# Sharing the first contraction steps of two weight chunks among four PSUM banks in a two-block network kernel

## What was changed

A new function `joint` takes two chunks at once and opens their four banks. Steps 0 to 2 run for both chunks in turn (step 0 of the first, step 0 of the second, step 1 of the first, ...); then the first chunk's steps 3 to 7 follow, and then the second's. Both chunks are waited for ahead of the first matmul. The slot of the first chunk is given free when its own last bank is closed. `joint` replaces `wide` for the first two chunks of the first projection (`in_a.cq`), of the even mixer (`even.qa`) and of each FFN (`a` and `g` of the first pair of tiles).

```diff
+SHARED = 3
...
+            def index_of(b):
+
+                return max(n for n, entry in enumerate(tiles) if entry[3] is b)
...
+            def joint(stages, xs, ready, lag=None):
+
+                work = []
+                for stage, keys, owner in stages:
+                    m, ws = chunk(stage)
+                    work.append((m, ws, [bank(key, owner) for key in keys]))
+                    tile_chunk[-2:] = [m, m]
+
+                def step(ws, bs, k):
+                    pe.wait_ge(xl_ready, SPLIT_AT[ready] + k + 1)
+                    for t, b in enumerate(bs):
+                        mm = three(b[:, :], ws, slice(t * P, (t + 1) * P), xs, k, slice(0, S), k == 0, k == KT - 1)
+                        if k == KT - 1:
+                            done(mm)
+
+                for k in range(SHARED):
+                    for _, ws, bs in work:
+                        step(ws, bs, k)
+                for m, ws, bs in work:
+                    for k in range(SHARED, KT):
+                        step(ws, bs, k)
+                    released[m] = (filled, index_of(bs[-1]) + 1)
+                    if lag is not None:
+                        ada_sums(lag)
...
             warm(5)
-            for c in range(2):
-                m, ws = chunk("in_a.cq")
-                wide([("cq", 2 * c + t) for t in range(2)], "act", ws, xa, KT, "x_a")
-                chunk_done(m)
-                ada_sums(1)
+            joint([("in_a.cq", [("cq", 2 * c + t) for t in range(2)], "act") for c in range(2)], xa, "x_a", 1)
...
-            for name in ("qa", "fa"):
-                project("even." + name, 2, "act", "x_even", xe, lag=1)
+            joint([("even.qa", [("even.qa", 2 * c + t) for t in range(2)], "act") for c in range(2)], xe, "x_even", 1)
+            project("even.fa", 2, "act", "x_even", xe, lag=1)
...
             def ffn(l):
                 for part, (lo, hi) in enumerate(FFN_PARTS):
-                    for t in range(lo, hi, 2):
+                    if part == 0:
+                        joint([(f"ffn{l}." + g, [("f" + g, l, i) for i in range(2)], owner)
+                               for g, owner in (("a", "act"), ("g", "dve"))], xf, f"x_ffn{l}", 1 if l == 0 else None)
+                    for t in range(2 if part == 0 else lo, hi, 2):
```

## What the kernel has to compute

```python
def first_block(...):
    ...
        hn = rms_norm(h, norm_pre[i])
        if i % 2 == 0:
            proj = hn @ w_in_a[j]            # 1024 -> 384 + 256 + 32 + 256 + 1024
...
def even_mixer(h, w_in, lb, norm_g, w_out):
    p = jnp.matmul(h, w_in).astype(jnp.float32)   # 1024 -> 3584, qa first, then fa, ia
...
def conv_glu_ffn(h, w_in, conv_w, conv_b, w_out):
    u = jnp.matmul(h, w_in)                        # 1024 -> 2 * 2816
    a, g = jnp.split(u, 2, axis=-1)
    a = causal_dwconv(a, conv_w, conv_b)
    return jnp.matmul(jax.nn.gelu(a) * g, w_out)
...
def second_block(...):
    for layer in range(DEPTH):
        h = modulate(x, norm_mix_g[layer], sh_m, sc_m)
        y = even_mixer(h, ...) if layer % 2 == 0 else odd_mixer(h, ...)
        x = x + g_m * y
        h = modulate(x, norm_ffn_g[layer], sh_f, sc_f)
        x = x + g_f * conv_glu_ffn(h, ...)
```

## Where the time went without the edit

| | |
|---|---|
| time, median of 3 (lowest, highest) | 2096.71 us (2095.12, 2099.38) |
| the profiled execution, its own time | 2094.21 us |
| span of its profile | 2092.4 us |
| granted TensorE clock, mean | 0.987 |
| TensorE matmul busy | 2004.0 us (96%) |
| weight load, VectorE, ScalarE, GpSimd busy | 75%, 49%, 37%, 38% |
| chain that ended last: TensorE, VectorE, ScalarE, GpSimd | 72%, 11%, 7%, 7% |
| TensorE idle behind `wl` (L2179), matmuls of L528 | 18.6 us in 24 waits |

### Profiler output for the unedited kernel

How to read it: one execution, slowest core, us unless ns; L and a number is a source line. 1 busy time by engine, 2 the same in 40 slices (tenths; PEclk the granted TensorE clock), 3 DMA queues, 4 the chain that set the end, 5 groups by cost and what they waited for, 6 DMA issues and landing times.

```text
span 2092.4 us, 24209 instructions
## 1 busy us (share of the span) xinstructions
PE 2004.0 (96%) x10094; PEld 1563.5 (75%) x10094; DVE 1023.0 (49%) x1504; ACT 776.1 (37%) x1194; POOL 800.7 (38%) x333
## 2 busy tenths in 40 slices
PE   6899999899999999998899999998999999999998
PEld 5676667588766589976678888885976777788776
DVE  5323576654477658834565745666501342221223
ACT  3332663423464331164233212323356433222331
POOL 3333463243554163212333443443423334344342
PEclk8999999999999999999999999999999999999999
DMA  5323102156501243111434354342211123223221
GB/s 184 94 69 91 61 1 92 57 166 202 175 8 58 84 161 101 61 61 61 141 111 151 127 176 141 106 142 90 92 61 41 48 74 101 86 93 104 93 63 66
DMA packets 202733, 203.61 MB, mean 97 GB/s; under 512 B 11871, under 2 KB 199523, under 8 KB 202624
## 3 DMA queue, kind: packets, MB, share of 16 engines
q1 hardware_dynamic: 200953, 200.90, 30.0%
q0 software_dynamic: 656, 1.01, 0.3%
q10 hardware_dynamic: 1015, 0.16, 0.0%
HBM read 199.10 MB, written 2.10 MB: 96 GB/s over the span
## 4 chain that ended last, share of the span: by engine, by line
PE 72%; DVE 11%; ACT 7%; POOL 7%; issue 2%; DMA 1%; SPq 0%; DVEq 0%; ACTq 0%
PE bank L528 41%; PE bank L1069 14%; POOL wl L2179 6%; ACT wh L1284 3%; PE bank L735 2%; PE bank L469 2%; DVE conv L2074 1%; PE bank L759 1%; DVE conv L2076 1%; PE bank L892 1%; DVE acc L1680 1%; PE bank L784 1%; DVE conv L2072 1%; PE bank L1131 1%; PE bank L1141 1%
## 5 line engine op out<-in xcount | busy, mean ns | idle before, releaser
L2179 POOL TENSOR_TENSOR wl<-ring,wh 128x2048 fp32r<-128x2048 f32 (+3 forms) x150 | 655.3, 4369 | 996.5 <-ACT wh L1284 996.5
L1284 ACT ACTIVATE wh<-ring 128x2048 fp32r<-128x2048 f32 (+3 forms) x150 | 265.2, 1769 | 234.0 <-PE bank L1069 129.9
L1680 DVE SCALAR_TENSOR_TENSOR acc<-ring,cs,acc 128x256 f32<-128x256 f32 x336 | 282.2, 840 | 12.0
L528 PE MATMUL bank<-xfh,wh 128*128 128x512 f32 x704 | 277.0, 394 | 11.1 <-POOL wl L2179 8.7
L528 PE MATMUL bank<-xfh,wl 128*128 128x512 f32 x704 | 274.2, 389 | 0.0
L528 PE MATMUL bank<-xfl,wh 128*128 128x512 f32 x704 | 274.2, 389 | 0.0
L528 PEld LDWEIGHTS bank<-xfh,wh 128*128 128x128 f32 x704 | 132.1, 188 | 46.1 <-POOL wl L2179 17.2
L528 PEld LDWEIGHTS bank<-xfh,wl 128*128 128x128 f32 x704 | 132.2, 188 | 27.9
L528 PEld LDWEIGHTS bank<-xfl,wh 128*128 128x128 f32 x704 | 132.2, 188 | 26.5
L1069 PE MATMUL bank<-hsph,wh 128*128 128x512 f32 x352 | 138.1, 392 | 2.1 <-POOL wl L2179 2.0
L1069 PE MATMUL bank<-hsph,wl 128*128 128x512 f32 x352 | 137.1, 389 | 0.0
(11 more groups left out here) (389 smaller groups left out, 4198.6 us busy)
## 6 DMA issues: line engine op xcount, KB each, us to landing
ring<-in_ada_w SPq DMA_DIRECT2D x48, 1024.0 KB, 5.3
ring<-in_ffn_w_in SPq DMA_DIRECT2D x44, 1024.0 KB, 5.2
ring<-in_w_in_b SPq DMA_DIRECT2D x14, 1024.0 KB, 5.4
ring<-in_even_w_in SPq DMA_DIRECT2D x14, 1024.0 KB, 5.1
ring<-in_ffn_w_out SPq DMA_DIRECT2D x16, 768.0 KB, 4.3
ring<-in_odd_w_in SPq DMA_DIRECT2D x12, 1024.0 KB, 5.3
ring<-in_ffn_w_out SPq DMA_DIRECT2D x16, 640.0 KB, 4.3
ring<-in_w_out SPq DMA_DIRECT2D x8, 1024.0 KB, 5.2
```

What stands on the lines that cost most here:

```text
L528: mm = eng.matmul(o, l_, r_, start=(first and i == 0), stop=(last and i == 2))
L1284: eng.activation(wh[:, m % SPLIT, 0:w], ring[:, n % RING, 0:w], ACT.Copy).then_inc(wh_ready, 1)
L1680: ins = eng.scalar_tensor_tensor(out=s, in0=w[:, k, :], scalar=cs[:, k:k + 1], in1=s, op0=ALU.mult, op1=ALU.add)
L2179: eng.tensor_tensor(wl[:, m % SPLIT, 0:w], ring[:, n % RING, 0:w], wh[:, m % SPLIT, 0:w].bitcast(F32), ALU.subtract).then_inc(wl_ready, 1)
```

## Timing with the edit

The kernel now needs 0.88% more time.

| | before | after |
|---|---|---|
| time, median (lowest to highest) | 2098.05 us (2095.12 to 2100.09) | 2116.84 us (2115.99 to 2118.69) |
| ratio, 95% interval | | 1.0088 (1.0074 to 1.0102) |
| profiled execution: own time, span | 2094.21, 2092.4 us | 2117.32, 2115.5 us |
| granted clock, mean | 0.987 | 0.981 |

The kernel became slower by 18.5 us (15.5 to 21.4 by the interval). Two lines of the page after: the busy times, and the matmuls of the FFN inputs with the idle time ahead of them, which was 11.1 us (8.7 us of it behind `wl`) before.

What follows compares the result with a forecast made beforehand. TensorE was taken to run matmuls back to back until a weight chunk is late, in the first projection and both FFNs. 4.6 + 11.2 + 0.4 = 16.2 us gave 2113 us; predicted 2112.5 us, range 2107 to 2117.

Steps and rivals of the forecast that it cites:

- First projection, forecast +4.6 us: First projection: the joint loop waits for both low parts, so TensorE starts near 83.35 instead of 78.78, 4.6 us later.
- FFNs, late third chunk, forecast +3.8 us each: Each FFN: the first chunk's last bank closes 3.8 us later, so TensorE idles some 4.6 us and the third chunk starts 3.8 us later.
- FFNs, the clock, forecast +1.8 us each: Each FFN, behind the idle: granted clock 0.50, 15 matmuls take 5.3 us instead of 3.5 us, +1.8 us.
- FFNs, nothing given back: Each FFN: later pairs hang on the same chain, so nothing recovers the delay; 5.6 us each, 11.2 us for two.
- Even mixer, forecast +0.4 us: Even mixer: only two copies precede the third high part, 8.1 us against 7.8 us of work, about +0.4 us net.
- The sum, 16.2 us: Whole kernel: first projection 4.6, two FFNs 11.2 and even mixer 0.4 us add to 16.2 us, so 2113 us.

## Review

### Why the prediction was right, and where its steps were off

The time went from 2098.05 to 2116.84 us, ratio 1.0088 (1.0074 to 1.0102); the forecast was 2112.5 us with a range of 2107 to 2117 us and slower with a chance of 0.95. It held, with 0.16 us to spare at the upper end. The main cause: the shared loop makes weight chunks late in two ways. In the first projection TensorE waits for two low parts before its first matmul instead of one (8.55 us of idle instead of 3.90 us); in each FFN the first chunk's bank closes 3.6 us later, and since the third chunk's high part stands behind that bank's copy, convolution and GELU, the third chunk starts 3.5 to 3.6 us later, after an idle of over 4 us that also drops TensorE's clock (45 matmuls in 12.09 and 12.90 us instead of 10.53 us). With the first projection alone changed the kernel took 1.0020 (1.0009 to 1.0031) of the time before, with the FFNs alone 1.0063 (1.0044 to 1.0081): 17.4 us of 18.5 us.

Step by step:

- **First projection, forecast +4.6 us.** The start moved by 4.8 us, from 78.78 to 83.58. When the wait for the second low part was put behind three steps of the first chunk, the idle was 3.9 us again and the cost gone (0.9991, 0.9977 to 1.0005), with the same four banks open. The late start was right in size and cause. The forecast put the clock at nothing here, though, and that missed 1.0 us: 13 matmuls instead of 9 ran at half speed behind the longer idle, and the third chunk came 24.51 instead of 23.48 us after the first matmul.
- **FFNs, late third chunk, forecast +3.8 us each.** Measured 3.57 and 3.49 us. The chain from the closed bank to TensorE was taken over unchanged from the profile before (5.4 us and 6.9 us), and after it measured 5.4 and 6.8 us. When ScalarE wrote the third chunk's high part ahead of the GELUs, the wait of 4.2 and 4.6 us shrank to 0.5 us or less. So the order of ScalarE's work makes the wait, and not the banks.
- **FFNs, the clock, forecast +1.8 us each.** The forecast took it from another stage, where 4.1 us of idle were followed by 5.3 us at a granted clock of 0.50, and counted 15 matmuls there. That count is wrong: the two windows that it adds up both count the matmuls that lie across their border. The timeline has 12 matmul steps of 0.43 to 0.44 us in these 5.3 us, which at 0.234 us would be 2.8 us, so the same rows give some 2.5 us. The third chunk's 45 matmuls took 12.09 and 12.90 instead of 10.53 us: 1.6 and 2.4 us, 2.0 us on average. With four filler matmuls in the idle, the chunk started as late but took 10.52 and 10.51 us. So the mechanism was right; that 1.8 us came so near is in part luck.
  - The Trainium skill, "TensorE: Matmul & The Clock Gate", section "What's actually happening", says the array has two clock states, 1.2 and 2.4 GHz, that the low one is the default and that activity lifts it. The traces agree on the two levels: 0.43 us from matmul to matmul at 0.50, 0.23 us at 1.00.
- **FFNs, nothing given back.** Right: the first FFN as a whole was 5.0 us longer, the second 5.7 us, about as much as the start of each had lost (3.57 and 1.56, 3.49 and 2.37 us).
- **Even mixer, forecast +0.4 us.** Mis-sized: the third chunk came 0.7 us later and the stage became 0.9 us longer. From the first chunk's last matmul to the third chunk's first it took 7.5 us, while the second chunk had 30 matmuls of 0.229 us, 6.9 us, left to do.
- **The sum, 16.2 us.** This step was incomplete. What the change costs in the trace is 4.8 us of start, 1.0 us of slow start, 5.0 and 5.7 us in the FFNs and 0.9 us in the even mixer, 17.4 us; the median moved by 18.5 us (15.5 to 21.4). The forecast took all other stages as fixed. Their waits are, but not their clock: the first projection has another 1.3 us, the odd mixer is 6.4 us longer and the even mixer's output projection 2.0 us shorter, at other granted clocks. Over seven other traces the odd mixer varies from 266.2 to 269.5 us; whether the 272.6 us of this trace come from the shift in time or from chance stays open.

Why the gain that sharing could have brought was so small: in the FFNs the normed input arrives every 1.45 us against a step of 1.4 us, so sharing three steps could save some 0.4 us; in the first projection the last tile's low part was begun at 57.6 us, and the first matmul ran at 78.78 us, so there was nothing to save.

### What to carry to other kernels

Before two chunks are interleaved so that a slow input can catch up, read how long TensorE really waits for that input, and then what hangs on the first chunk's end: here a saving of 0.4 us moved a bank by 3.6 us, and the release of a weight slot and a chain of 12 us hung on it. A loop that opens two chunks should wait for the second where it first uses it; that alone removed the cost in one stage. An idle like those of 4.1 to 4.6 us here is to be priced with the slow matmuls behind it, and so is an idle that only grows (from 3.9 to 8.55 us: 1.0 us more of slow matmuls). Cheap filler matmuls brought that part back in the FFNs. Matmuls are to be counted in the timeline and not by adding up windows.

### What the runs showed of the hardware that was not expected

In the kernel that writes the third chunk's high part ahead of the GELUs, a VectorE instruction of 0.75 us took 5.09 us (1066.15 to 1071.24) when it was issued while GpSimd ran its low part (1065.99 to 1070.69), and ended 0.55 us behind it. The Trainium skill, "SBUF — State Buffer", section "Who interferes with whom", says that a VectorE instruction with two SBUF inputs contends with a GpSimd instruction that reads SBUF, and that the port pair they share is an exclusive lock. The trace agrees: the instruction that stood reads `a_raw` and `conv`, and GpSimd's reads `ring` and `wh`, all in SBUF.

The granted clock also fell where TensorE hardly stood: in the odd mixer after, TensorE was busy 9.67 of 10 us at 0.66, and then 10.00 of 10 us at 0.83, where the trace before has 0.83 and 1.00. The stretch ahead of it was alike in both, at 9.1 and 9.2 us busy.
